# Three-part float32r down products in a mixture-of-experts stage, with the weight split shared by ScalarE and VectorE

## The diff under test

Down weights are split as gate and up weights are: ScalarE copies the high part of each tile's down weights in two halves, VectorE subtracts for the low part, both into one place. The turned activation is split in two parts too, and a down product becomes three float32r matmuls. The raw down weights have two places where they had four, and their load for tile t-2 is issued after the gate and up loads of tile t. ScalarE evicts both halves of the output, VectorE none. The split is done for every tile, also where the expert stays the same.

```diff
@@ -43,6 +43,7 @@
 GU = 2 * D_EXPERT
 FK = D_EXPERT // P
 W_PLACES = 4
+DN_PLACES = 2
 W_AHEAD = 2
 ROW_PLACES = 3
 MOE_TILES = (TOP_K * (SEQ + N_SAMPLE) + N_EXPERTS * (P - 1)) // P
@@ -1982,8 +1983,9 @@
     t.tile_expert = keep("tile_expert", [1, MOE_TILES], I32)
     t.tile_load = keep("tile_load", [1, MOE_TILES], I32)
     t.tile_place = keep("tile_place", [1, MOE_TILES], I32)
+    t.tile_place_dn = t.logits[0:1, :, :].rearrange("p t n -> p (t n)")[:, 0:MOE_TILES].bitcast(I32)
     t.w_gu = keep("w_gate_up", [P, W_PLACES, 2, KC, D_EXPERT])
-    t.w_dn = keep("w_down", [P, W_PLACES, FK, D_MODEL])
+    t.w_dn = keep("w_down", [P, DN_PLACES, FK, D_MODEL])
     t.slot_rows = keep("slot_rows", [P, ROW_PLACES, D_MODEL])
     freed = t.w_gu[:, :, :, :, :].rearrange("p a c k n -> p (a c k n)").rearrange("p (t n) -> p t n", n=D_MODEL)
     t.x1_rows, t.g_final_row = freed[:, 0:TILES, :], freed[:, TILES, :]
@@ -2003,7 +2005,7 @@
     n = place_ahead(e)
     for c, w in enumerate((t.w_gate, t.w_up)):
         engine.dma_start(t.w_gu[:, n, c, :, :], w[e].rearrange("(p k) n -> p k n", p=P)).then_inc(t.w_ahead[e], 16)
-    engine.dma_start(t.w_dn[:, n, :, :], t.w_down[e].rearrange("(k p) n -> p k n", p=P)).then_inc(t.w_ahead[e], 16)
+    engine.dma_start(t.w_dn[:, (e + 1) % DN_PLACES, :, :], t.w_down[e].rearrange("(k p) n -> p k n", p=P)).then_inc(t.w_ahead[e], 16)
 
 
 def gather_rows(pool, t, tile):
@@ -2172,6 +2174,7 @@
                 link(dve.tensor_tensor_scan(turns[:, :], new[:, :], new[:, :], 0.0, ALU.add, ALU.bypass))
                 link(dve.tensor_copy(t.tile_place[:, :], turns[:, :]))
                 link(dve.tensor_scalar(t.tile_place[:, :], t.tile_place[:, :], W_PLACES - 1, None, ALU.bitwise_and))
+                link(dve.tensor_scalar(t.tile_place_dn[:, :], t.tile_place[:, :], DN_PLACES - 1, None, ALU.bitwise_and))
 
                 link(dve.scalar_tensor_tensor(here[:, :], te_row[:, :], 1.0, turns[:, :], ALU.add, ALU.is_equal))
                 link(dve.scalar_tensor_tensor(here[:, :], turns[:, :], float(W_AHEAD), here[:, :], ALU.is_le, ALU.mult))
@@ -2268,7 +2271,8 @@
         xT = sb("slot_rows_T", [P, 2, 2, KC, P], F32R)
         gate = sb("silu_gate", [P, 2, D_EXPERT])
         act_rows = sb("expert_act", [P, 2, D_EXPERT])
-        aT = sb("expert_act_T", [P, 2, FK, P])
+        aT = sb("expert_act_T", [P, 2, 2, FK, P], F32R)
+        dn_split = sb("w_down_split", [P, 2, FK, D_MODEL], F32R)
         y = sb("expert_out", [P, 2, D_MODEL])
         gu_ps = ps("gate_up_ps", [P, 2, GU])
         xT_ps = ps("slot_rows_T_ps", [P, 2, BANK])
@@ -2282,7 +2286,8 @@
         gu_hi, gu_lo = TileCount("w_gate_up_hi", 2), TileCount("w_gate_up_lo", 2)
         gu_done, silu = TileCount("gate_up_in_psum", 1), TileCount("silu_done", 1)
         a_done, aT_done = TileCount("act_done", 1), TileCount("aT_in_psum", 1)
-        aT_kept = TileCount("aT_kept", 1)
+        aT_hi, aT_kept = TileCount("aT_hi_kept", 1), TileCount("aT_kept", 1)
+        dn_hi, dn_lo = TileCount("w_down_hi", 2), TileCount("w_down_lo", 2)
         y_done = TileCount("y_in_psum", 2)
         y_kept = [TileCount("y_half0_kept", 1), TileCount("y_half1_kept", 1)]
 
@@ -2290,12 +2295,37 @@
 
             return engine.value_load(t.tile_place[0:1, tile:tile + 1], min_val=0, max_val=W_PLACES - 1)
 
+        def place_dn(engine, tile):
+
+            return engine.value_load(t.tile_place_dn[0:1, tile:tile + 1], min_val=0, max_val=DN_PLACES - 1)
+
+        def raw_dn(engine, tile, c):
+            return w_dn[:, bass.ds(place_dn(engine, tile), 1), :, c * BANK:(c + 1) * BANK].rearrange("p a k n -> p (a k) n")
+
+        def low_dn(engine, tile):
+            for c in range(2):
+                raw, cols = raw_dn(engine, tile, c), slice(c * BANK, (c + 1) * BANK)
+                dn_hi.reached(engine, tile, c)
+                own_wait(engine, t)
+                engine.tensor_tensor(dn_split[:, 1, :, cols], raw, dn_split[:, 0, :, cols].bitcast(F32), ALU.subtract)\
+                      .then_inc(dn_lo.sem, 1)
+
         PRODUCTS = ((0, 0), (1, 0), (0, 1))
 
         with nc.Block() as block:
 
             @block.sync
             def _(sp):
+                def load_dn(tile):
+                    e = sp.value_load(t.tile_expert[0:1, tile:tile + 1], min_val=0, max_val=N_EXPERTS - 1)
+                    load = sp.value_load(t.tile_load[0:1, tile:tile + 1], min_val=0, max_val=1)
+                    at = place_dn(sp, tile)
+                    dn_lo.reached(sp, tile - DN_PLACES, 1)
+                    own_wait(sp, t)
+                    sp.dma_start(w_dn[:, bass.ds(at, 1), :, :].rearrange("p a k n -> p (a k) n"),
+                                 t.w_down[bass.ds(e, 1), :, :].rearrange("e (k p) n -> p (e k) n", p=P),
+                                 cond=load).then_inc(dn_loaded[tile % W_PLACES], 16)
+
                 for tile in range(MOE_TILES):
                     e = sp.value_load(t.tile_expert[0:1, tile:tile + 1], min_val=0, max_val=N_EXPERTS - 1)
                     load = sp.value_load(t.tile_load[0:1, tile:tile + 1], min_val=0, max_val=1)
@@ -2308,11 +2338,10 @@
                         sp.dma_start(w_gu[:, bass.ds(at, 1), n, :, :].rearrange("p a k n -> p (a k) n"),
                                      w[bass.ds(e, 1), :, :].rearrange("e (p k) n -> p (e k) n", p=P),
                                      cond=load).then_inc(gu_loaded[tile % W_PLACES], 16)
-                    y_done.reached(sp, tile - W_PLACES, 1)
-                    own_wait(sp, t)
-                    sp.dma_start(w_dn[:, bass.ds(at, 1), :, :].rearrange("p a k n -> p (a k) n"),
-                                 t.w_down[bass.ds(e, 1), :, :].rearrange("e (k p) n -> p (e k) n", p=P),
-                                 cond=load).then_inc(dn_loaded[tile % W_PLACES], 16)
+                    if tile >= 2:
+                        load_dn(tile - 2)
+                load_dn(MOE_TILES - 2)
+                load_dn(MOE_TILES - 1)
                 gu_lo.reached(sp, MOE_TILES - 1, 1)
                 own_wait(sp, t)
                 load_combine_inputs(sp, t)
@@ -2359,18 +2388,15 @@
                     last.then_inc(aT_done.sem, 1)
 
                 def down(tile):
-                    u, at = tile % 2, place(pe, tile)
+                    u = tile % 2
                     aT_kept.reached(pe, tile)
-                    pe.wait_ge(dn_loaded[tile % W_PLACES], 16 * (tile // W_PLACES) + 16)
-                    if tile < W_AHEAD:
-                        pe.wait_ge(t.w_ahead[tile], 48)
                     for c in range(2):
                         y_kept[c].reached(pe, tile - 1)
-                        own_wait(pe, t)
+                        dn_lo.reached(pe, tile, c)
                         for k in range(FK):
-                            last = pe.matmul(y_ps[:, c, :], aT[:, u, k, :],
-                                             w_dn[:, bass.ds(at, 1), k, c * BANK:(c + 1) * BANK]
-                                             .rearrange("p a n -> p (a n)"), start=(k == 0), stop=(k == FK - 1))
+                            for m, (a, b) in enumerate(PRODUCTS):
+                                last = pe.matmul(y_ps[:, c, :], aT[:, u, a, k, :], dn_split[:, b, k, c * BANK:(c + 1) * BANK],
+                                                 start=(k == 0 and m == 0), stop=(k == FK - 1 and m == 2))
                         last.then_inc(y_done.sem, 1)
 
                 turn_rows(0)
@@ -2413,12 +2439,11 @@
                     dve.tensor_tensor(act_rows[:, u, :], gu_ps[:, u, D_EXPERT:GU], gate[:, u, :], ALU.mult)\
                        .then_inc(a_done.sem, 1)
 
-                def keep_y(tile):
+                def low_act(tile):
                     u = tile % 2
-                    y_done.reached(dve, tile, 1)
-                    if tile >= 2:
-                        dve.wait_ge(y_stored[u], 16 * (tile // 2))
-                    dve.tensor_copy(y[:, u, BANK:D_MODEL], y_ps[:, 1, :]).then_inc(y_kept[1].sem, 1)
+                    aT_hi.reached(dve, tile)
+                    dve.tensor_tensor(aT[:, u, 1, :, :], aT_ps[:, 0:FK * P].rearrange("p (k c) -> p k c", c=P),
+                                      aT[:, u, 0, :, :].bitcast(F32), ALU.subtract).then_inc(aT_kept.sem, 1)
 
                 split_gu(0)
                 split_rows(0)
@@ -2428,9 +2453,8 @@
                     multiply(tile)
                     if tile + 1 < MOE_TILES:
                         split_rows(tile + 1)
-                    if tile:
-                        keep_y(tile - 1)
-                keep_y(MOE_TILES - 1)
+                    low_act(tile)
+                    low_dn(dve, tile)
 
             @block.scalar
             def _(act):
@@ -2466,15 +2490,26 @@
                     u = tile % 2
                     aT_done.reached(act, tile)
                     y_done.reached(act, tile - 2, 1)
-                    act.activation(aT[:, u, :, :], aT_ps[:, 0:FK * P].rearrange("p (k c) -> p k c", c=P), ACT.Copy)\
```

(19 more changed lines are left out.)

## The computation

```python
D_MODEL, D_EXPERT = 1024, 256      # 16 experts, float32 throughout

def hmoe(x, w_group, b_group, w_erouter, b_erouter, w_gate, w_up, w_down):
    ...                            # gates: top-1 group of 4, then top-2 of its 4 experts
    a = jax.nn.silu(jnp.einsum('nd,gedf->ngef', xt, w_gate)) * jnp.einsum('nd,gedf->ngef', xt, w_up)
    y = jnp.einsum('ngef,gefd->nd', a * gates[..., None].astype(a.dtype), w_down)
    return y.reshape(B, T, D).astype(x.dtype)
```

## Baseline

| what | before |
|---|---|
| time, median of 3 | 1521.99 us |
| the profiled execution's own time | 1524.4 us, span 1522.6 us |
| PE busy over the span | 1329.0 us (87%) |
| DVE busy | 797.3 us (52%) |
| ACT busy | 665.7 us (44%) |
| PE busy in 1280 to 1320 us, an expert stretch | 39.99 of 40 us, granted clock 1.00 |
| DVE, ACT busy in the same stretch | 26.49 us, 23.16 us |

### Its profile

The page is one execution under the profiler, slowest core; times in us unless marked ns, Lnnn a source line. Parts: engine busy times, 40 slices in busy tenths (PEclk is TensorE's granted clock), DMA queues, the critical chain, the costliest instruction groups (busy, mean ns, idle before and its releaser), DMA issues. The chain is left out here.

```text
span 1522.6 us, 26211 instructions
## 1 busy us (share of the span) xinstructions
PE 1329.0 (87%) x8895; PEld 962.6 (63%) x8895; DVE 797.3 (52%) x1118; ACT 665.7 (44%) x1086; POOL 149.9 (10%) x175
## 2 busy tenths in 40 slices
PE   7999999996898989768999898699849999999940
PEld 6878888884665655455656665588637666666720
DVE  4321122104555565537777777644366676666637
ACT  5410222013555565545556565423235556556612
POOL 1000000000000000100000000000011222222026
PEclk9999999998998999979999999899959999999975
DMA  5622432276686878547789795354277997632277
GB/s 200 206 89 74 129 122 85 78 225 205 229 274 225 289 246 307 179 163 240 255 261 309 246 327 174 119 167 152 111 274 276 410 410 275 211 121 96 84 289 256
DMA packets 159645, 319.15 MB, mean 210 GB/s; under 512 B 21815, under 2 KB 50906, under 8 KB 155418
## 3 DMA queue, kind: packets, MB, share of 16 engines
q1 hardware_dynamic: 146666, 274.48, 52.6%
q0 software_dynamic: 7200, 26.22, 5.1%
q10 hardware_dynamic: 5648, 16.78, 2.8%
HBM read 318.79 MB, written 55.77 MB: 246 GB/s over the span
## 5 line engine op out<-in xcount | busy, mean ns | idle before, releaser
L2398 DVE TENSOR_TENSOR w_gate_up_split<-w_gate_up,w_gate_up_split 128x2048 fp32r<-128x2048 f32 x64 | 143.8, 2288 | 109.1 <-ACT w_gate_up_split L2447 108.4
L2349 PE MATMUL gate_up_ps<-w_gate_up_split,slot_rows_T 128*128 128x512 f32 x768 | 186.0, 398 | 4.1 <-DVE slot_rows_T L2406 4.0
L327 PE MATMUL proj_ps<-w_in_split,x_T_hi 128*128 128x512 f32 x576 | 183.5, 395 | 0.0
L2349 PEld LDWEIGHTS gate_up_ps<-w_gate_up_split,slot_rows_T 128*128 128x128 f32 x768 | 143.3, 190 | 39.4 <-DVE slot_rows_T L2406 10.3
L1181 PE MATMUL turns_and_scores_ps<-ident,pages 128*128 128x128 f32 (+1 forms) x1088 | 149.3, 284 | 18.4 <-issue 7.5
L1181 PEld LDWEIGHTS turns_and_scores_ps<-ident,pages 128*128 128x128 f32 (+1 forms) x1088 | 124.9, 148 | 52.6 <-issue 52.1
L2447 ACT ACTIVATE w_gate_up_split<-w_gate_up 128x2048 fp32r x62 | 115.3, 1908 | 33.6 <-issue 33.6
L327 PEld LDWEIGHTS proj_ps<-w_in_split,x_T_hi 128*128 128x128 f32 x576 | 109.0, 189 | 22.6
L461 ACT ACTIVATE proj_rows<-proj_ps,sum_squares 128x512 f32<-128x512 f32 x36 | 24.8, 690 | 224.4 <-PE proj_ps L327 220.2
L2371 PE MATMUL expert_out_ps<-w_down,expert_act_T 128*128 x256 | 115.3, 593 | 1.3 <-ACT expert_out L2477 1.3
L1713 PE MATMUL mix_out_ps<-w_out_split,oT_split 128*128 128x512 f32 x432 | 105.1, 400 | 9.4 <-DVE oT_split L1775 9.4
(11 more groups left out here) (231 smaller groups left out, 1940.5 us busy)
## 6 DMA issues: line engine op xcount, KB each, us to landing
pages<-in_cache_s SPq DMA_DIRECT2D x256, 256.0 KB, 4.4
pages<-in_cache_d SPq DMA_DIRECT2D x226, 256.0 KB, 4.5
w_gate_up<-in_w_gate SPq DMA_DIRECT2D x34, 1024.0 KB, 8.2
w_gate_up<-in_w_up SPq DMA_DIRECT2D x34, 1024.0 KB, 10.1
w_down<-in_w_down SPq DMA_DIRECT2D x34, 1024.0 KB, 12.1
scratch_moe_out<-expert_out ACTq DMA_DIRECT2D x32, 512.0 KB, 4.2
w_in_now<-in_w_in SPq DMA_DIRECT2D x48, 256.0 KB, 3.1
pages_ahead<-in_cache_d SPq DMA_DIRECT2D x30, 256.0 KB, 3.4
```

The source lines that it names most:

```text
L327: last = pe.matmul(pj_ps[:, n % PJ_BANKS, :], h[:, k, at], w[g % 2][:, k, :], start=(k == 0 and m == 0), stop=(k == KC - 1 and m == 2))
L2349: last = pe.matmul(gu_ps[:, u, :], xT[:, u, a, k, :], gu_split[:, u, b, k, :], start=(k == 0 and m == 0), stop=(k == KC - 1 and m == 2))
L2398: dve.tensor_tensor(gu_split[:, u, 1, at, :].rearrange("p k (c n) -> p k c n", c=2), raw[:, at, :, :], gu_split[:, u, 0, at, :].bitcast(F3 ...
```

## Measured

Slower: a run takes 0.79% more time than it did.

| kernel | median us | ratio to before, 95% interval |
|---|---|---|
| before | 1521.63 | |
| changed | 1533.63 (1532.37 to 1535.48, 4 runs) | 1.0079 (1.0058 to 1.010) |

The changed kernel is 12.0 us slower. The two profiled executions differ by 1533.7 - 1522.6 = 11.1 us. From the first to the last of the 32 copies of the turned activation (ScalarE) it took 1459.8 - 1141.3 = 318.5 us before and 1469.5 - 1140.0 = 329.5 us after: with 11.0 us the expert tiles hold nearly all of the difference.

The account below looks back on a forecast made before the run. TensorE bounds before; then a loop through three engines does, 9.7 + 0.6 + 1.9 + 0.4 = 12.6 us a tile. That is 2.35 us more in each of 31 or 32 tiles, about 74 us: 1596 us, range 1575 to 1625.

Parts of the forecast that it names:

- What bounds the changed kernel: Expert tiles: a loop through ScalarE, VectorE and TensorE becomes 12.6 us a tile and replaces TensorE as the bound.
- What ScalarE gets: Between activation copy and gate and up split: second half of the output, 0.59 us, and two down copies, 1.9 us.
- ScalarE's time without work: Between activation copy and gate and up split: 1.12 us on issue, kept within the 9.7 us loop.
- the 1.12 us of issue: ScalarE, after issuing the store and before the gate and up split: 1.12 us spent on issue, part of the loop.
- two register loads: Loads of the place in the loop: an estimated 0.4 us added, part hidden; 1583 us if they hide, 1620 if exposed.
- the sum by the prediction: ScalarE from activation copy to gate and up split: 2.00 us before, plus 0.6, 1.9 and 0.4 us.
- TensorE's saving: Down product in each tile: twelve float32r matmuls take 2.87 us where float32 took 3.58, 0.7 us less.
- The strongest other side: ScalarE's 3.00 us wait absorbs the work, TensorE stays the bound: 0.7 us less a tile, 1500 us; chance of faster 0.05.

## Looking back

### Why the prediction was right in direction and wrong in size

**What bounds the changed kernel: right.** The prediction said that the expert tiles leave TensorE's bound for a loop through three engines: copy of the turned (transposed) activation on ScalarE, the rest of ScalarE's queue up to the gate and up split, VectorE's low parts of those weights, the multiply, the turn on TensorE, and the next copy. In the trace of the changed kernel these sections take 3.13 + 2.16 + 4.42 + 0.94 = 10.65 us, the length of a tile (10.25 to 10.27 us before), and TensorE waits 0.53 us in each tile for the multiply. This loop is the main cause of the 12.0 us: between the first and the last copy, 31 tiles, it adds 329.5 - 318.5 = 11.0 us of the 11.1 us between the two profiled executions. From 1150 to 1475 us ScalarE stood idle for 0.0 us ahead of the down copies, so the raw down weights, in two places now and loaded later, never made it wait. The table has the sections' mean over 30 of the 31 distances between copies, without the last, where no split follows.

| kernel | copy to split (ScalarE) | to the low parts (VectorE) | to the multiply | to the next copy | tile |
|---|---|---|---|---|---|
| before | 1.97 | 2.15 | 4.41 | 1.78 | 10.31 |
| changed | 3.12 | 2.17 | 4.41 | 0.96 | 10.67 |
| changed, second half evicted by VectorE | 2.72 | 2.18 | 4.41 | 1.02 | 10.33 |
| changed, store ahead of the down copies | 4.77 | 2.15 | 4.41 | 0.97 | 12.30 |
| changed, ScalarE's down copies halved | 2.80 | 2.17 | 4.42 | 1.00 | 10.39 |
| changed, VectorE's down parts halved | 3.12 | 2.20 | 4.41 | 0.96 | 10.69 |

Among the kernels with the change almost only the first section differs, and the tile goes with it. Two runs show that ScalarE's place in the loop counts, and VectorE's total work doesn't. With the second half of the output evicted by VectorE again the kernel took 1524.6 us, 9 us less, though VectorE had more to do. With VectorE's down subtraction halved it took 1535.9 us, no less, though VectorE had 31.5 us less to do.

**What ScalarE gets: right within 0.1 us.** The second eviction was put at 0.59 us and moved it on by about 0.48, half of the 0.95 us of both; the down copies were put at 1.9 us and moved it on by 1.90.

**The step that failed: ScalarE's time without work.** The prediction carried the 1.12 us of issue ahead of the gate and up split over into the changed loop, and added 0.4 us for two register loads. In the trace of the changed kernel neither is left: idle time ahead of that split is 0.0 us where it was 32.9 us, and from the copy to the split it is 3.13 us where the sum by the prediction (2.00 + 0.6 + 1.9 + 0.4) was 4.9. The 0.4 us came from no row, and no run here prices a register load. The cause is in the order of the program, and it was in the diff. Before, the store stood right behind the eviction and waited for it, so ScalarE had nothing queued while its sequencer issued the store and, next in the program, loaded the place of the weights. The change puts the two down copies between eviction and store, and 1.9 us of copies now cover that time. The run that moved only the store back ahead of the copies shows it: 1586.9 us, 53 us more, with a 1.18 us gap ahead of the first copy, and a mean of 4.77 us from the copy of the activation to the split, near the 4.9. That is inside the predicted 1575 to 1625 us: the forecast was of a kernel with the old place of the store.

**The sum made over.** The change adds 0.48 + 1.90 = 2.38 us to ScalarE's stretch and takes about 1.25 us of uncovered issue away (it was 1.72 us from the one eviction's start to the split, of which the 0.48 stay), so the loop grows by 1.13 us, from about 9.5 (10.65 - 1.13) to 10.65. The prediction had 9.7 before the change: it took 0.7 us from the multiply's end to the next copy, and the trace of the changed kernel has 0.53 there. Before the change, the loop had about 0.75 us of slack under TensorE's 10.25 us. What is left is 0.4 us a tile.

**TensorE's saving: right in kind, a little large, and worth nothing.** 0.7 us a tile was forecast; the down products fell from 3.58 to 3.02 us, 0.56. The Trainium skill, FP8 and Floating Point Precision, "TensorE Precision Notes", says that a true float32 product takes four passes. By that rule three products of one pass each would take three quarters of the float32 product, an estimated 2.7 us; the measured 3.02 us is above it. TensorE spends the saving in waits, for VectorE's parts of the rows (22.2 us from 1150 to 1475 us, where it was 1.6) and for the multiply.

**The strongest other side,** that ScalarE's 3.00 us wait for the turn absorbs the new work, did not come about: the wait only fell to 2.55 us, while the tile grew. It is part of the loop and not spare time.

**What stays open.** When ScalarE's stretch was shortened by 0.40 us in the mean (the eviction moved) or by 0.32 us (its down copies halved, 1526.4 us), a tile fell by 0.34 and 0.28 us. So most of it was paid, and a little came back between the multiply and the next copy, where TensorE isn't always ready in time. With the eviction moved, the turn waited for the multiply in 13 of 24 tiles, where in the changed kernel it waited in all 23. A loop over two tiles, through VectorE's split of the rows behind the multiply and TensorE's whole round up to the turn, adds up to 20.63 us in the trace of that run, 10.32 a tile. That would be the next bound; it was not tested by a run of its own.

### What to carry to other kernels

When work is added to an engine that is part of a loop, add up the loop section by section from start to start, and for every stretch without work marked as issue ask what is queued ahead of it in the new order. Independent work placed between an engine's last result and the DMA issue that waits for this result covered, in this kernel, the issue and the stretch without work behind it: the place of one store was worth 53 us, more than four times the whole effect of the change. An idle time of 3 us on an engine isn't slack if what it waits for depends on what that engine did a few microseconds before.

### What was not expected of the hardware

- A store that waits for its own engine's eviction costs far more than its 0.34 us of issue: the gap, with the issue in it, was 1.18 us, and in the tile shown gaps of 0.19 and 0.43 us followed ahead of the next two instructions.
- With ScalarE's copies made shorter (0.52 us from start to start where it had been 0.95), 0.36 us of issue time came into sight ahead of the next split, so 0.86 us less of copying gave 0.37 us in the tile shown, and 0.32 us in the mean.
- In the kernel with the store moved forward, TensorE's granted clock was 0.96 from 1280 to 1360 us, where all the others had 1.00. In one tile 24 gate and up matmuls took 7.32 us, against 5.78 in the changed kernel, with a granted clock of 0.50 from 1312 to 1314 us, the lower of its two levels (1.2 of 2.4 GHz). Before it fell, TensorE had been idle for 1.74 us, turned the activation in 0.44 us and been idle for 0.76 us. It cost nothing there, as the next turn still had to wait 0.64 us for the multiply.
